# Hybrid attention / delta-rule / conformer step on 8 cores: first layer rebuilt, arena and raw weight ring laid out anew

### What is the reference?

```python
# layer 0
h = rms_norm(x, norm_gain[0])                    # needs sum of x*x per token
qa, ka, va, za, qkv_b, a_b, b_b, z_b = split_even(h @ w_in_even)   # a_b, b_b: 8 columns each
o_a = sink_attention(qa, ka, va, window 128, sinks) * silu(za)     # 16 heads of 64
q, k, v = split(silu(causal_conv4(qkv_b)))                         # 8 heads of 128
g, beta = gates(a_b, b_b)
o_b, state = gated_delta_rule(q, k, v, g, beta, s0)                # unit triangular solve per 128 rows
x = x + concat(o_a, rms_norm(o_b) * silu(z_b)) @ w_out_even
# layer 1
val, gate, z = split(rms_norm(x) @ w_in_odd, 3)
c = layer_norm(causal_conv31(val * sigmoid(gate)))
x = x + (silu(c) * silu(z)) @ w_out_odd
y = rms_norm(x)                                  # plus the caches and states
```

### Which lines change?

- Start: the squares of x are no longer made between the `act_hi` copies but behind them, between the first pieces of the projections; their sums run on VectorE and GpSimd in two running sums instead of one on GpSimd.
- Gate weights: the block "ab" of the weight stream (two halves of 512 KB, 96 matmuls of 260 columns) is gone. Its 16 columns come in one load of 128 x 256; both split parts stand side by side in one stationary operand, 64 matmuls of 260 columns.
- Attention: the key window is 360 wide instead of 392, in 2 blocks and the cache instead of 3 and the cache; bias and maximum are one instruction.
- Solve: one step per slot instead of all in one; the masks L5 and L6 (GpSimd) are gone, and the matmuls read sub-blocks of `mt` instead.
- Back half of the heads: `vp`, `q` and `S0` on ScalarE instead of VectorE.
- Arena: laid out anew. The raw ring has 4 places, then 7 from eight halves behind the last "vb" (once attention is done), then 12. A place is taken by the load that was last held longest ago.
- `HI_AHEAD` is empty and `AHEAD` 67, so each `w_hi` stands as early as its buffer allows; the slot numbers of all steps are new.

```diff
-KEY0 = SEQ - 2 * W
+KEY0 = SEQ - OWN - 32 - W
-KB = NKEY // 3
+KBS = 2
+KB = NKEY // KBS
+UNMASKED = 5
-PLAIN_OF = {"g": "01011", "v": "01011", "z": "10111", "o1": "01010"}
+WAY_OF = {"kb": "2", "vb": "2", "g": "01011", "v": "01011", "z": "10111", "o1": "01010"}
-STANDING = ("kb", "vb", "ab", "ka", "va")
+STANDING = ("kb", "vb", "ka", "va")
-MORE = 6
+SOONER, MORE = 3, 8
+WIDER_AT = 8
 WIDE = LAST_HALF[AT["zb", 1]] + 17 + RAW
-PLACE = [i % RAW if i < WIDE else (i - WIDE + RAW) % (RAW + MORE) for i in range(len(HALVES))]
+WIDER = LAST_HALF[AT["vb", H - 1]] + WIDER_AT
+def places():
+    held, out = [-1] * (RAW + MORE), []
+    for i in range(len(HALVES)):
+        n = RAW if i < WIDER else RAW + SOONER if i < WIDE else RAW + MORE
+        out.append(min(range(n), key=lambda place: held[place]))
+        held[out[-1]] = i
+    return out
...
-        ["qk", "mc"], ["solve", "attn"], ["Xt", "X", "L4"]]
+        ["qk", "mc"], ["solve6"], ["solve5"], ["solve4"], ["solve3"], ["solve2"], ["solve1", "attn"], ["Xt", "X", "L4"]]
+ON_ACT = ["q", "S0"] + [f"vp{c}" for c in range(NC)]
-HI_AHEAD = {'kb': 45, 'vb': 10, 'qb': 30, 'qa': 36, 'ka': 3, 'va': 32, 'zb': 23, 'za': 43, 'o0': 40, 'g': 4, 'v': 37, 'z': 8, 'o1': 64}
-AHEAD = 9
+HI_AHEAD = {}
+AHEAD = 67
...
+    for k in range(KT):
+        at_ = X_AT[0] + X_AT[1] * k
+        put(at_ / 2, "x", ["square:act"], k)
+        if k not in SUM_FIRST:
+            put((at_ + X_AT[2]) / 2, "x", [f"sum:{SUM_ON[k]}"], k)
     for k in range(KT):
         start += [("act", "x", "hi", k), ("dve", "x", "lo", k)]
-        start += [("act", "x", "square", k), ("pool", "x", "sum", k)]
...
+                if i == WIDER:
+                    sp.wait_ge(*after("att", "out", HEADS - 1))
+                    sp.wait_ge(keys_out, 48)
...
+            def gate(name):
+                    for k in range(4 * n, 4 * n + 4):
+                        for a_ in (act_hi, act_lo):
+                            for a in range(2):
+                                ins = pe.matmul(gp[:, a, 0:HALF], w_ab_all[:, 32 * k:32 * k + P], a_[:, k, a * HALF:(a + 1) * HALF],
+                                                start=(k == 0 and a_ is act_hi), stop=(k == KT - 1 and a_ is act_lo))
...
-                    for b in range(3):
+                    for b in range(KBS):
                         pe.transpose(turn_ps[0:KB, ck(b)], prob[n % 2][:, b * KB:(b + 1) * KB], ident)
...
-                    for b in range(3):
+                    for b in range(KBS):
                         pe.matmul(turn_ps[:, 0:HD], prob_t[n % 2][0:KB, b, :], v_tok[0:KB, b, vcol], start=(b == 0), stop=False)
...
+                elif name[0:2] == "vp":
+                    ins = copy(vp, back_ps[:, ck(2)], bp[:, c_:c_ + 1])
+                elif name == "q":
+                    ins = copy(qs, back_ps[:, ck(1)], gates[:, h, KEG, NC - 1:NC])
+                elif name == "S0":
+                    ins = copy(st, back_ps[:, ck(3)])
...
-                    return stt(prob[b], turn_ps[:, 0:KEYS], HD ** -0.5, cst[:, C_MASK:C_MASK + KEYS], MUL, ADD)
+                    return dve.tensor_tensor_reduce(prob[b], turn_ps[:, 0:KEYS], cst[:, C_MASK:C_MASK + KEYS], HD ** -0.5,
+                                                    sink, ADD, ALU.max, amax[b])
                 if name == "max":
-                    order(dve.tensor_reduce(amax[b], prob[b], AX_X, ALU.max))
-                    order(tt(amax[b], amax[b], sink, ALU.max))
-                    ts(nmax[b], amax[b], -1.0)
-                    return tt(dsink[b], sink, amax[b], SUB)
+                    return ts(nmax[b], amax[b], -1.0)
```

More of the change, by code:

```diff
@@ L139 @@
 RAW, SPLIT = 4, 3
-MORE = 6
-PLAIN = []
+SOONER, MORE = 3, 8
+WAYS = []
 for _i, (_b, _, _) in enumerate(HALVES):
-    _pattern = PLAIN_OF.get(BLOCKS[_b][0], "0")
-    PLAIN.append(_pattern[_i % len(_pattern)] == "1")
+    _kind, _j = BLOCKS[_b]
+    _pattern = WAY_OF.get(f"{_kind}{_j}", WAY_OF.get(_kind, "0"))
+    WAYS.append(_pattern[_i % len(_pattern)])
+PLAIN = [way == "1" for way in WAYS]
 SPLITS = [i for i, plain in enumerate(PLAIN) if not plain]
 SPLIT_NO = {i: n for n, i in enumerate(SPLITS)}
+WIDER_AT = 8
 WIDE = LAST_HALF[AT["zb", 1]] + 17 + RAW
-PLACE = [i % RAW if i < WIDE else (i - WIDE + RAW) % (RAW + MORE) for i in range(len(HALVES))]
+WIDER = LAST_HALF[AT["vb", H - 1]] + WIDER_AT
[6 more added lines that the diff above has]
+    return out
+PLACE = places()
 LOADS = [PLACE[:i + 1].count(place) for i, place in enumerate(PLACE)]
@@ L208 @@
+    (0, 3, 1, 0, 2, 2),
+    (0, 10, 10, 5, 2, 7),
+    (0, 3, 0, 1, 0, 4),
+    (3, 18, 0, 2, 8, 3),
+    (0, 1, 4, 0, 4, 0),
+    (0, 10, 11, 3, 1, 7),
+    (0, 1, 0, 2, 0, 3),
+    (0, 5, 5, 18, 1, 6),
+    (0, 0, 1, 5, 0, 1),
+    (0, 11, 0, 0, 4, 0),
+    (0, 1, 0, 0, 3, 0),
+    (0, 1, 0, 0, 12, 5),
+    (1, 1, 0, 0, 5, 2),
 )
 ATT_STEPS = (
[L211 to L219, removed]
@@ L237 @@
[L237 to L241, removed]
+    (6, 6, 22),
+    (10, 18, 29),
+    (13, 20, 32),
+    (14, 11, 25),
+    (16, 5, 14),
+    (13, 5, 15),
+    (22, 8, 13),
+    (5, 9, 13),
+    (7, 4, 15),
+    (7, 15, 16),
+    (9, 19, 23),
+    (11, 16, 18),
+    (11, 15, 19),
+    (11, 9, 12),
+    (10, 8, 16),
+    (5, 7, 12),
+)
+SAMPLE_STEPS = (14, 10, 21, 6, 53, 8, 7)
@@ new lines @@
+X_AT = (-1, 1, 6, 3, 4)
+SUM_ON = ["dve", "pool"] * (KT // 2)
+SUM_FIRST = [SUM_ON.index(e) for e in ("dve", "pool")]
+SQ_RING = 5
+SQ_ORDER = [k for k in range(KT) if k not in SUM_FIRST]
+HI_AHEAD = {}
+LO_LATER = {'kb': 0, 'vb': 0, 'qb': 1, 'qa': 3, 'ka': 1, 'va': 5, 'zb': 1, 'za': 1, 'o0': 1, 'g': 1, 'v': 4, 'z': 5, 'o1': 3}
+AHEAD = 67
+AB_AT = (9, 7, 6, 0, 1)
+GATE_AT = (0, 2, 8)
+VA_AT = (23, 11)
+Z_PUT = 0
+LAST_AT = 3
+STATE_AT = 19
+OUT_AT = (-7.0, -6.0, 0, 0.5, 1.5, 9.0, 12.0, -3.5, -5.0, 7.0, 10.5)
@@ L256 @@
-Q_AT = (1.5, 3.0, 5.0, 9.0)
-POOL_SPLITS = ("kb", "vb")
+    (4.0, 2.5, 5.0, 9.0, 1.5, 1.0),
+    (6.5, 6.0, 7.5, 10.5, 15.0, 2.0),
+    (0.0, 4.0, 8.5, 13.0, -3.5, 3.0),
+    (-1.0, 5.5, 6.5, 14.0, 4.5, 0.5),
+)
+Q_AT = (0.5, 2.5, 3.0, 10.0)
 def splits_rest(i):
-    kind = BLOCKS[HALVES[i][0]][0]
-    return "pool" if kind in POOL_SPLITS and i > 8 else "dve"
+    return "pool" if WAYS[i] == "2" and i > 8 else "dve"
 def build_plan():
@@ L294, in build_plan @@
                 put(at_ / 2, "conv", group, c)
[L295 to L298, removed]
+            if (kind, i) == ("kb", 0):
+                at_ = 2 * s + AB_AT[0]
+                put(at_ / 2, "gate", ["hi:act", "rest:dve"])
+                for n in range(4):
+                    at_ += AB_AT[n + 1]
+                    put(at_ / 2, "gate", [f"mm{n}:pe"])
+                put((at_ + GATE_AT[0]) / 2, "gate", ["evac:dve"])
+                put((at_ + GATE_AT[1]) / 2, "gate", ["ab:pe", "tok:dve", "exp:act", "log:dve"])
+                put((at_ + GATE_AT[2]) / 2, "gate", ["sums:pe", "factors:dve", "exps:act", "minus:dve", "rows:pool"])
         elif kind in ("ka", "va"):
@@ L554, in hybrid_step @@
         qss, osum, nq, f_a, f_b = (tiny(8) for _ in range(5))
-        amax, nmax, esum, dsink, esink = ([tiny(1), tiny(1)] for _ in range(5))
+        amax, nmax, esum, esink = ([tiny(1), tiny(1)] for _ in range(4))
         rden = tiny(HEADS)
@@ L590, in hybrid_step @@
         assert KT * OUTS <= 2 * HALF_OWN * CF
-        sq_2, gf_row = arena[:, u_at:u_at + D], arena[:, z_at:z_at + D]
-        more_raw = cut(MORE * HW_).rearrange("p (r c) -> p r c", r=MORE)
+        sq_2, gf_row = arena[:, u_at:u_at + D], arena[:, 2048:2048 + D]
+        y_t = chunks(arena[:, u_at:u_at + D])
+        sq_3 = [arena[:, taps_at + i * BLK:taps_at + (i + 1) * BLK] for i in range(2)]
+        mean, ln_diag = cut(OUTS), cut(OUTS)[0:OUTS]
+        assert top <= q_at
+        more_at = [q_at, qa_at, qa_at + HW_, q_at + HW_]
+        assert qa_at + 2 * HW_ <= after_keys and q_at + 2 * HW_ <= qa_at
+        top = after_keys
         x1_t = chunks(cut(D))
-        mean, ln_diag = cut(OUTS), cut(OUTS)[0:OUTS]
+        for _ in range(MORE - 4):
+            more_at.append(top)
+            cut(HW_)
         count, at_value = {}, {}
@@ L639, in raw, with dve_or_pool_sum @@
         def raw(i):
-            return w_raw[:, PLACE[i], :] if PLACE[i] < RAW else more_raw[:, PLACE[i] - RAW, :]
+            if PLACE[i] < RAW:
+                return w_raw[:, PLACE[i], :]
+            lo = more_at[PLACE[i] - RAW]
+            return arena[:, lo:lo + HW_]
+        def dve_or_pool_sum(engine, tt, k):
+            e = [SUM_ON[first] for first in SUM_FIRST].index(SUM_ON[k])
+            mine = [i for i in SQ_ORDER if SUM_ON[i] == SUM_ON[k]]
+            engine.wait_ge(*after("x", "square", k))
+            if k == mine[0]:
+                engine.wait_ge(*after("x", "square", SUM_FIRST[e]))
+            else:
+                engine.wait_ge(*after("x", "sum", mine[mine.index(k) - 1]))
+            return tt(ssq[e], ssq[e], sq[SQ_ORDER.index(k) % SQ_RING], ADD)
         def cd(c_):
```

(94 more changed lines are left out.)

197 lines of the change are left out of this document (96 added, 101 removed), and 16 rows, old and new, of the table HEAD_STEPS.

### What did one profiled run look like?

How to read it: one execution, slowest core, us unless ns; L and a number is a source line. 1 busy time by engine, 2 the same in 40 slices (tenths; PEclk the granted TensorE clock), 3 DMA queues, 4 the chain that set the end, 5 groups by cost and what they waited for, 6 DMA issues and landing times.

```text
span 855.3 us, 12932 instructions; the slowest of 8 cores (841.9 to 855.3 us)
## 1 busy us (share of the span) xinstructions
PE 760.2 (89%) x4887; PEld 583.7 (68%) x4887; DVE 620.4 (73%) x1250; ACT 351.2 (41%) x636; POOL 226.9 (27%) x246
## 2 busy tenths in 40 slices
PE   3899979899899999898999776788899999989995
PEld 3689869798788898687987554456555555545653
DVE  6976597888767687677778877347745999884644
ACT  6544424243334443434437432155652322125532
POOL 4623553545334334442333313030000000000000
PEclk9699999999999999899999997589999999999999
DMA  8773442252333324322345663068999999997993
GB/s 247 230 221 101 136 119 91 76 163 89 102 99 93 121 75 152 98 75 67 100 113 153 201 220 100 33 216 255 330 318 319 322 275 319 307 334 235 290 321 147
DMA packets 44077, 155.32 MB, mean 182 GB/s; under 512 B 5240, under 2 KB 5624, under 8 KB 43632
## 3 DMA queue, kind: packets, MB, share of 16 engines
q1 hardware_dynamic: 42048, 146.51, 54.8%
q0 software_dynamic: 1968, 7.99, 3.4%
HBM read 150.41 MB, written 4.07 MB: 181 GB/s over the span
## 4 chain that ended last, share of the span: by engine, by line
PE 46%; DVE 23%; DMA 11%; issue 10%; POOL 5%; ACT 3%; SPq 0%; DVEq 0%; POOLq 0%; ACTq 0%
PE acc L751 14%; PE acc L747 9%; PE acc L741 8%; DMA arena<-wt 6%; DVE arena L1275 6%; DVE w_lo L1275 5%; DVE arena L1278 5%; DMA w_raw<-wt 4%; POOL arena L1779 3%; PE acc L754 2%; DVE arena L1665 2%; ACT w_hi L1022 2%; PE acc L877 1%; PE turn_ps L888 1%; DVE arena L1282 1%
## 5 line engine op out<-in xcount | busy, mean ns | idle before, releaser
L1022 ACT ACTIVATE w_hi<-w_raw 128x1024 fp32r<-128x1024 f32 x153 | 160.9, 1055 | 164.4 <-PE acc L751 65.5
L1275 DVE TENSOR_TENSOR w_lo<-w_raw,w_hi 128x1024 fp32r<-128x1024 f32 x123 | 159.7, 1306 | 58.4 <-ACT w_hi L1022 57.7
L747 PE MATMUL acc<-w_hi,act_hi 128*128 128x512 f32 x294 | 142.0, 483 | 18.6 <-DVE w_lo L1275 17.8
L751 PE MATMUL acc<-act_hi,w_hi 128*128 128x260 f32 x544 | 123.6, 309 | 18.6 <-DVE act_lo L1278 16.4
L747 PE MATMUL acc<-w_hi,act_lo 128*128 128x512 f32 x294 | 119.8, 408 | 0.0
L747 PE MATMUL acc<-w_lo,act_hi 128*128 128x512 f32 x294 | 119.7, 407 | 0.0
L751 PE MATMUL acc<-act_lo,w_hi 128*128 128x260 f32 x544 | 111.8, 288 | 0.0
L751 PE MATMUL acc<-act_hi,w_lo 128*128 128x260 f32 x544 | 111.3, 287 | 0.0
L751 PEld LDWEIGHTS acc<-act_hi,w_hi 128*128 128x128 f32 x544 | 86.5, 196 | 30.4 <-issue 14.8
L747 PEld LDWEIGHTS acc<-w_hi,act_hi 128*128 128x128 f32 x294 | 57.8, 197 | 56.5 <-DVE w_lo L1275 36.3
L741 PE MATMUL acc<-arena 128*128 128x512 f32 x192 | 88.7, 592 | 0.0
(11 more groups left out here) (249 smaller groups left out, 1159.3 us busy)
## 6 DMA issues: line engine op xcount, KB each, us to landing
w_raw<-wt SPq DMA_DIRECT2D x182, 512.0 KB, 5.2
arena<-wt SPq DMA_DIRECT2D x84, 512.0 KB, 11.0
arena<-x SPq DMA_DIRECT2D x8, 520.0 KB, 11.8
arena<-gate_rows POOLq DMA_DIRECT2D x8, 256.0 KB, 5.3
out_u<-arena POOLq DMA_DIRECT2D x1, 1056.0 KB, 11.4
arena<-xo POOLq DMA_DIRECT2D x1, 1024.0 KB, 5.7
arena<-gf POOLq DMA_DIRECT2D x1, 1024.0 KB, 11.0
out_y<-arena SPq DMA_DIRECT2D x4, 256.0 KB, 2.5
```

The lines of the kernel that those rows point to most:

```text
L747: ins = pe.matmul(acc[:, BANK[b], :], a_[:, k, part_of(b)], w_[:, w_at, kk * BLK:(kk + 1) * BLK], start=first, stop=last)
L751: ins = pe.matmul(acc[:, BANK[b] + a, 0:HALF], w_[:, w_at, kk * P:(kk + 1) * P], a_[:, k, a * HALF:(a + 1) * HALF], start=first, stop=last)
L1022: return act.activation(out, in_, ACT.Copy, scale=scale)
L1275: return dve.tensor_tensor(out, a, b, op)
```

### What were the times without the change?

| | before |
|---|---|
| median of 3 runs | 858.08 us |
| the profiled execution: time, span of its slowest core | 857.09 us, 855.3 us |
| PE busy | 760.2 us (89%) |
| DVE busy | 620.4 us (73%) |
| ACT busy | 351.2 us (41%) |
| POOL busy | 226.9 us (27%) |
| moved by DMA | 155.32 MB, mean 182 GB/s |
| mean granted TensorE clock, by core | 0.941 to 0.954 |

### What did the forecast say?

Four successive bounds: TensorE waiting for `act_lo`, TensorE nearly full in the first layer, a latency chain through the last head, then DMA. Terms summed to 23 to 33 us, so about 829 us, 8 times in 10 between 813 and 847.

### Faster or slower?

Change in run time: -3.3%.

| | before | after |
|---|---|---|
| median | 856.76 us (4 runs) | 828.96 us (821.69 to 832.25, 4 runs) |
| ratio, 95% interval | | 0.967 (0.958 to 0.976) |
| span of the slowest core | 855.3 us | 824.9 us |
| PE, DVE, ACT, POOL busy | 760.2, 620.4, 351.2, 226.9 us | 742.3, 586.4, 366.3, 179.4 us |
| moved by DMA | 155.32 MB | 154.17 MB |

A forecast was written before the change was run, and what follows sets the result against it.

The forecast's parts named there:

- The start: Where TensorE waits for `act_lo`: moving squares and sums behind the copies saves 16 us of VectorE, 8 to 10 us kept.
- The first evacuation: At the start: the moved sums now delay it, one reason why only 8 to 10 of 16 us remain.
- The first layer: Up to about 500 us, TensorE nearly full: fewer matmuls for gates and attention, a few short waits spared; 10 to 14 us.
- Attention's share: In the first layer: a third of attention's block transposes and weighting matmuls goes, 7 us.
- The gates' share: In the first layer: 32 of 96 gate matmuls go, at 0.23 us each; at most 7 us, likelier 4.
- VectorE's and GpSimd's lighter attention and solve spare a few short waits: In the first layer: less work on these two engines removes a few short waits; no size of its own given.
- about cancel: Chain through the last head: removing the L5 and L6 masks and moving `vp` to ScalarE about cancel, 0 to 4 us.
- The hole: From 500 to 560 us, a latency chain through the last head that keeps its links: 0 to 4 us.
- the ring: During the hole: three more places take 1.5 MB, at 311 GB/s 5 us less of the DMA-bound rest.
- The other side: `vp`, `S0`, exponentials queue behind splits awaiting raw weights; last head 20 us later, 855 us, not faster; no separate chance given.

### Why was the prediction right?

The time (829 us forecast, 828.96 measured) was right, and the terms behind it were not: two were too small and one had the wrong sign. That they cancelled is luck. Up to the last projection block the mean core gained 36.6 us and the slowest 31.3; the time, which goes by the slowest core, fell by 27.8 us in the median.

**Main cause.** TensorE's first layer is 25.8 us shorter (465.5 to 439.7 us from the end of its first projection block of own tokens to the end of its last, mean of the cores): TensorE is busy for 14.6 us less (429.2 to 414.6) and idle for 11.1 us less (36.3 to 25.2). The second cause is the larger ring of raw weights: with the old one the changed kernel took 844.29 us instead of 831.87 on the same chip, 12 us. Of the 14.6 us, attention's narrower key window is 8.7: alone in the kernel before it took that much off TensorE's busy time and gave 8.2 us. The idle time hangs on the order of the instructions. With all of the change in place but the first layer's slot numbers of before, TensorE was idle for 46.9 us instead of 25.2 and the kernel took 858.83 us, against 860.49 for the kernel before, ratio 0.9995. That is shown for this mixture of old slots and a new order of the weight splits. What refitting the order would give the kernel before without the lighter work was not tried, and which edits brought the 11.1 us stays open.

**The start: "8 to 10 us" failed.** I argued that `act_lo`, slowed to 1.79 us by GpSimd's sums beside it, would take 0.76 us once the sums moved. It does (0.758), and the first two weight halves are used up 11 us earlier (27.4 us instead of 38.4). But the eighth half of the next block is used up 3 us later (58.3 against 55.3 us). Two steps failed. First, 8.9 of the 16.4 us that TensorE waited for `act_lo` were the wait before its first matmul, which no quicker copy shortens; up to the end of the second half TensorE's idle time fell by 5.5 us (8.2 to 2.7, mean of the cores). Second, the moved work was priced at nearly nothing. From there to the eighth half of the next block TensorE's idle time rose from 1.9 to 11.2 us, now for `w_lo`: the squares stand ahead of `w_hi` in ScalarE's queue and wait for VectorE's sums, so that a half that had landed at 33.3 us was split from 38.6 us on. Two of these sums take 1.6 us, with GpSimd at its own sums beside them, where others of the same size take 0.7. With the squares put back the kernel took 831.29 us, against 831.87, and that end came 3.2 us earlier. The first evacuation, which the forecast feared would be delayed by the sums, was not what TensorE waited for. The mechanism of the slow copies agrees with the Trainium skill, "SBUF — State Buffer", section "Who interferes with whom": a VectorE instruction with two SBUF inputs contends with a GpSimd instruction that reads SBUF. This case's trace agrees, 1.79 us with GpSimd at work and 0.758 us without.

**The first layer: "10 to 14 us" was too small.** It took 25.8 us less. The part that is TensorE's own work was forecast well (14.6 us less busy), though a part of the 14.6 is the granted clock (0.959 to 0.974 in the second half of the layer). Attention's share was forecast at 7 us from two groups of matmuls, by busy time over count, and measured 8.2 us. By the distance of their starts the two groups take only 5.2 us less, so that the close figure is in part luck. The narrower scores and key and value projections, which were not counted, take 1.2 us less in the same way (39.9 to 38.7), and the rest is not traced to a group. The gates' share was near its likelier value of 4 us: 32 matmuls put back cost 3.8 us of TensorE where they stand (0.12 us each, half of the 0.23 that busy time over count gave), 1.7 us at the end of the first-layer projections, and nothing that could be measured at the end. The term that failed is "VectorE's and GpSimd's lighter attention and solve spare a few short waits": priced at next to nothing, the waits that went measured 11.1 us.

**`vp` on ScalarE: "about cancel" is right for a link and wrong for the kernel.** These are the copies of 128x128 between the matmuls of the recurrence (`vp`, `q`, `S0`). A link of the recurrence's chain takes 0.36 us on one engine and 0.38 on the other. Put back on VectorE in the changed kernel, these steps cost 20 us (852.08 against 831.87), 18.7 us of them by the end of the first-layer projections; moved to ScalarE in the kernel before, they gained nothing (861.27 against 857.28); with the old slots in the changed kernel the two engines could not be told apart (858.83 and 857.08). So the 20 us look like the price of an order in which these steps stand ahead of their inputs: ScalarE waited 22 us for the recurrence's matmuls between 130 and 322 us while TensorE waited 0.6 us for ScalarE, and VectorE has other work behind them. That this is the reason for all of the 20 us is argued from these waits, not shown. The Trainium skill, "Perfetto Trace Analysis", section "Optimizing Scalar/DVE Operations", says that offloading to ScalarE may make sense where VectorE is saturated; here VectorE was busy 145 of 188 us (77%) in that stretch of the kernel before, and the move alone did not pay.

**The hole: "0 to 4 us" and "5 us" for the ring were too small together.** The stretch from the last first-layer projection to the first output projection went from 74.4 to 62.8 us, 11.6 less. With the old ring it was 6.8 us longer, so 4.8 us are the chain's and the work's around it, a little over the forecast. The ring's term was mis-sized: 1.5 MB at 311 GB/s is 5 us, and it measured 12, of which 6.8 us in this stretch and most of the rest behind it. The 1.5 MB did come (68.7 MB moved at the start of the stretch instead of 67.2). The rest is a higher rate: from 20 to 40 us behind the hole DMA moves 308 GB/s instead of 254, and a little more after it (321 against 314). I had priced the bytes and taken the 278 GB/s behind the hole for what DMA could do there; it was the rate of a ring too short.

**The other side** (855 us, since `vp` and the exponentials queue behind splits that wait for weights, and the last head ends 20 us later) did not happen with the new slots. The slots of before gave a time of that size, 858.8 us, but not by that mechanism: TensorE waited mostly for VectorE there, and the time was lost ahead of the last head's chain.

### What carries over to other kernels?

Split a stretch into busy and idle time of the engine that bounds it before pricing a change. Here the busy time that would go was forecast well (11 to 14 us, 14.6 measured), and the idle time that would go was forecast as a few short waits (11.1 us measured).

When queues are in order and an order is fitted by hand or by search, the price of a part can hang on the order. Test it both ways, taken out of the new kernel and put alone into the old one. Work taken off the bounding engine counted in full in the old order (the key window, 8.2 us). The move between two engines that do not bound gave 20 us one way and nothing the other, so there the part and the order belong together.

When work is moved away from the head of a chain, look at what stands behind its new place in each queue. Before calling a stretch DMA-bound, compare its DMA share and GB/s with the best stretch of the same kernel: 0.89 and 278 stood beside 0.96 and 311 here, and a deeper ring gave 12 us where the bytes fetched ahead are 5.

### What did the runs show of the hardware?

- A VectorE `scalar_tensor_tensor` of 128x520 with two SBUF inputs takes 0.758 us, and 1.79 us while GpSimd runs `tensor_tensor` beside it.
- 32 fp32r matmuls of 260 columns, each with its own weights, cost 0.12 us each, the distance between their starts (in the stretch from 60 to 120 us of the changed kernel the granted clock was 1.00), while the profile gives one a mean of 283 ns, since the records of neighbours overlap. So the price of one more is the distance between starts.
- A ring of 12 places of 512 KB instead of 10 (and 7 instead of 4 ahead of it) raised the DMA rate from 254 to 308 GB/s in the stretch from 20 to 40 us behind a stall.
